# Head norm moved into the delta rule's steps, with a skewed output projection and router

### What does this kernel compute?

```python
o_fwd = _chunk_gated_delta_rule(q, k, v, g_f, beta_f)          # a scan over chunks
o_bwd = rev(_chunk_gated_delta_rule(rev(q), rev(k), rev(v), rev(g_b), rev(beta_b)))
o = jnp.swapaxes(o_fwd + o_bwd, 1, 2)
o = _rmsnorm(o, head_norm_w) * jax.nn.silu(z.reshape(B, T, H, Dh))     # head norm
o_delta = o.reshape(B, T, DELTA_WIDTH)
...
h = h + jnp.einsum('btc,cd->btd', jnp.concatenate([o_delta, o_pool], axis=-1), w_out)
xn = _rmsnorm(h, norm_ffn_w[i])
probs = jax.nn.softmax(jnp.einsum('btd,de->bte', xn, router_w).astype(jnp.float32), axis=-1)
gate, idx = lax.top_k(jnp.swapaxes(probs, 1, 2), cap)          # cap = 256
xg = xn[bidx, idx]
hh = jax.nn.silu(jnp.einsum('becd,edf->becf', xg, w_gate)) * jnp.einsum('becd,edf->becf', xg, w_up)
y = jnp.einsum('becf,efd->becd', hh, w_down) * gate[..., None].astype(xn.dtype)
out = _rmsnorm(h + jnp.zeros_like(xn).at[bidx, idx].add(y), norm_final_w)
```

### What was edited?

The head norm of the pair of tiles (8+p, 7-p) is computed in step p+10 of the delta rule, once both directions have finished them; the pairs 6 and 7 follow the last step. GpSimd squares, VectorE sums and scales, ScalarE takes the root as Exp(-0.5 Ln), TensorE transposes. In the projection's loop TensorE computes tile tc, transposes tile tc-1 and does the router of tile tc-2; its norm too uses Ln and Exp. The load of w_out is issued in the delta rule's last step. The copies of expert units change: unit 18 leaves PRE, the two copies of steps 13 and 15 go, and the projection issues four instead of three.

```diff
+        def pe_head(e, p):
+            for i, c in enumerate(CX):
+                e.wait_ge(S["on_v"], 6 * p + 5 + i)
...
+                for h in range(4):
+                    op = e.transpose(pb16(c.b3)[:, h * 128:(h + 1) * 128], OGB[i][:, h * 128:(h + 1) * 128], identb[:, :])
...
+        def act_head_rt(e, p):
+            e.wait_ge(S["on_v"], 6 * p + 2)
+            e.activation(out=HRS, in_=HSS, func=AF.Ln, bias=epsc[:, :], scale=1.0 / 128).then_inc(S["on_rt"], 1)
+            e.wait_ge(S["on_rt"], 2 * p + 1)
+            e.activation(out=HRS, in_=HRS, func=AF.Exp, scale=-0.5).then_inc(S["on_rt"], 1)
...
+        def dve_head(e, p):
+            e.wait_ge(S["on_rt"], 2 * p + 2)
+            for i, n in enumerate((8 + p, 7 - p)):
+                e.tensor_tensor(out=OACC[:, n, :, :], in0=OACC[:, n, :, :], in1=HRS[:, 4 * i:4 * i + 4].unsqueeze(2).to_broadcast([128, 4, 128]), op=ALU.mult).then_inc(S["on_v"], 1)
...
+        def pool_head(e, p):
+            e.wait_ge(S["do_acc0"], 5 * (p + 9))
+            e.wait_ge(S["do_acc1"], 5 * (p + 9))
+            for i, n in enumerate((8 + p, 7 - p)):
...
+                e.tensor_tensor(out=TMPO[:, :, :], in0=OACC[:, n, :, :], in1=OACC[:, n, :, :], op=ALU.mult).then_inc(S["on_sq"], 1)
...
# pe_delta, in each step (the other engines have calls like it)
+                    if t >= 10:
+                        pe_head(e, t - 10)
...
# pe_stage3
-            for tc in range(-1, NTC + 1):
+            for tc in range(NTC + 2):
...
+                if tc >= 2:
+                    t0 = tc - 2
+                    e.wait_ge(S["n2_cp"], 2 * t0 + 2)
...
+                if 1 <= tc <= NTC:
+                    t1 = tc - 1
+                    e.wait_ge(S["n2_v"], t1 + 1)
...
# pool_delta, last step (was in pool_stage3)
+                if t == NTC - 1:
...
+                    e.dma_start(out=WOUT[:, :, :], in_=wout_d.rearrange("(c p) n -> p c n", p=128)).then_inc(S["wo_in"], 16)
+            pool_head(e, 7)
...
-PRE = sorted([6, 18] + list(range(3, 2 * E, 2)))
+PRE = sorted([6] + list(range(3, 2 * E, 2)))
...
-PRE_DELTA = [1, 3, 5, 7, 9, 11, 13, 15]
-PRE_OUT = [3, 8, 13]
+PRE_DELTA = [1, 3, 5, 7, 9, 11]
+PRE_OUT = [1, 5, 9, 13]
```

More of the change, by code:

```diff
@@ L71 @@
 ds_m0 ds_m1 ds_s0 ds_s1 ds_b0 ds_b1 do_acc0 do_acc1
-on_v on_rt on_tr on_cp
-wo_in op_mm op_h n2_sq n2_rt n2_v n2_bf n2_tr n2_cp rt_lg rt_v rt_ex
+on_sq on_v on_rt on_tr on_cp
+wo_in op_mm op_h n2_sq n2_rt n2_v n2_bf n2_tr n2_cp rt_lg rt_v rt_ex rt_p
 wgu_in0 wgu_in1 wgu_in2 wd_in0 wd_in1 wd_in2 pre_done
@@ L269, in build_nc @@
         OT = view(OFF_B, [128, 4, T], BF16)
-        TMPO = view(OFF_A + 32 * K, [128, 4, 128], F32)
-        OGB = view(OFF_A + 34 * K, [128, 512], BF16)
+        TMPO = view(OFF_F + 27 * K, [128, 4, 128], F32)
+        OGB = [view(OFF_F + 25 * K + i * K, [128, 512], BF16) for i in range(2)]
+        HSS, HRS = small[:, 8:16], small[:, 16:24]
         WOUT = view(OFF_B + 16 * K, [128, 8, D], BF16)
@@ L474, in pe_delta @@
                         op.then_inc(S["du_pm" + c.d], 1)
+            pe_head(e, 6)
+            pe_head(e, 7)
+        def pe_head(e, p):
+            for i, c in enumerate(CX):
+                e.wait_ge(S["on_v"], 6 * p + 5 + i)
+                e.wait_ge(S["do_acc" + c.d], 5 * min(NTC, p + 10))
+                if p == 7:
+                    e.wait_ge(S["on_cp"], 14)
+                for h in range(4):
+                    op = e.transpose(pb16(c.b3)[:, h * 128:(h + 1) * 128], OGB[i][:, h * 128:(h + 1) * 128], identb[:, :])
+                op.then_inc(S["on_tr"], 1)
         def pe_dv(e, d_, t):
@@ L540, in pe_s1 @@
             e.wait_ge(S["ds_ek" + c.d], 2 * u + 1)
+            if u >= 10:
+                e.wait_ge(S["on_cp"], 2 * (u - 10) + 2)
             for h in range(4):
@@ L574, in pe_o2 @@
             op.then_inc(S["ds_o" + c.d], 1)
[L576 to L586, removed]
         def pe_stage3(e):
             e.wait_ge(S["wo_in"], 16)
-            for tc in range(-1, NTC + 1):
[L591 to L594, removed]
+            e.wait_ge(S["du_rv0"], 112)
+            e.wait_ge(S["du_pt0"], 160)
+            for tc in range(NTC + 2):
+                if tc < NTC:
+                    ts_ = slice(tc * 128, (tc + 1) * 128)
+                    if tc == 0:
+                        e.wait_ge(S["on_cp"], 16)
                     for half in range(2):
-                        pb = 2 * (t1 % 2) + half
-                        if t1 >= 2:
-                            e.wait_ge(S["op_h"], 2 * (t1 - 2) + half + 1)
+                        pb = 2 * (tc % 2) + half
+                        if tc >= 2:
+                            e.wait_ge(S["op_h"], 2 * (tc - 2) + half + 1)
                         for cc in range(8):
@@ L602, in pe_stage3 @@
                         op.then_inc(S["op_mm"], 1)
[L603 to L606, removed]
+                if tc >= 2:
+                    t0 = tc - 2
+                    e.wait_ge(S["n2_cp"], 2 * t0 + 2)
+                    if t0 >= 2:
+                        e.wait_ge(S["rt_ex"], t0 - 1)
+                        e.wait_ge(S["rt_v"], 2 * (t0 - 1))
+                    for dc in range(8):
+                        op = e.matmul(pf(6 + t0 % 2)[:, 0:16], XN2Ts[t0 % 2][:, dc, :], rws[:, dc, :], start=(dc == 0), stop=(dc == 7))
+                    op.then_inc(S["rt_lg"], 1)
+                if 1 <= tc <= NTC:
+                    t1 = tc - 1
+                    e.wait_ge(S["n2_v"], t1 + 1)
+                    if t1 >= 1:
+                        e.wait_ge(S["n2_cp"], 2 * t1)
                     else:
@@ L609, in pe_stage3 @@
                         e.wait_ge(S["ds_s1"], 16)
+                        e.wait_ge(S["du_rv1"], 112)
+                        e.wait_ge(S["du_pt1"], 160)
                     for dc in range(8):
-                        op = e.transpose(pf(4 + dc // 4)[:, (dc % 4) * 128:(dc % 4 + 1) * 128], XN2Fs[tc % 2][:, dc * 128:(dc + 1) * 128], ident[:, :])
+                        op = e.transpose(pf(4 + dc // 4)[:, (dc % 4) * 128:(dc % 4 + 1) * 128], XN2Fs[t1 % 2][:, dc * 128:(dc + 1) * 128], ident[:, :])
                     op.then_inc(S["n2_tr"], 1)
[L613 to L620, removed]
         def pe_topk(e):
-            e.wait_ge(S["rt_v"], 64)
+            e.wait_ge(S["rt_p"], 32)
             for tc in range(NTC):
@@ L822, in act_delta @@
                 if t < NTC:
+                    if t >= 10:
+                        act_head_rt(e, t - 10)
                     for c in CX:
@@ L831, in act_delta @@
                         e.activation(out=c.PP[1][:, :, 1, :], in_=vP(c.b1)[:, :, 1, :], func=AF.Copy).then_inc(S["du_pt" + c.d], 1)
+                    if t >= 10:
+                        act_head(e, t - 10)
                     for c in CX:
@@ L841, in act_delta, with act_head @@
                             e.activation(out=c.NTB[BLK[b], :, BLK[b]], in_=c.RB[1][BLK[b], :, :], func=AF.Copy).then_inc(S["du_pt" + c.d], 1)
+            for p in (6, 7):
+                act_head_rt(e, p)
+                act_head(e, p)
+        def act_head_rt(e, p):
[3 more added lines that the diff above has]
+            e.activation(out=HRS, in_=HRS, func=AF.Exp, scale=-0.5).then_inc(S["on_rt"], 1)
+        def act_head(e, p):
+            for i, c in enumerate(CX):
+                n = 8 + p if i == 0 else 7 - p
+                e.wait_ge(S["on_tr"], 2 * p + 1 + i)
+                e.wait_ge(S["ds_p0"], 2 * p + 18)
+                e.wait_ge(S["ds_p1"], 2 * p + 18)
+                e.activation(out=OT[:, :, n * 128:(n + 1) * 128], in_=pb16(c.b3)[:, 0:512].rearrange("p (a b) -> p a b", b=128), func=AF.Copy).then_inc(S["on_cp"], 1)
         def act_em(e, c, t):
@@ L857, in act_powers @@
             e.activation(out=c.PP[(j + 1) % 2], in_=vP(c.b1), func=AF.Copy).then_inc(S["du_pt" + c.d], 1)
[L859 to L869, removed]
         def act_stage3(e):
-            for tc in range(NTC + 1):
+            for tc in range(NTC + 2):
                 if tc < NTC:
@@ L879, in act_stage3 @@
                         e.wait_ge(S["n2_bf"], tc - 1)
-                        e.wait_ge(S["n2_rt"], tc - 1)
-                        e.wait_ge(S["n2_v"], 2 * (tc - 2) + 1)
+                        e.wait_ge(S["n2_v"], tc - 1)
                     e.activation(out=XN2Fs[b][:, :], in_=HB[tc % 4][:, :], func=AF.Square, accum_out=small[:, sc:sc + 1]).then_inc(S["n2_sq"], 1)
                     e.wait_ge(S["n2_sq"], tc + 1)
-                    e.activation(out=small[:, sc + 1:sc + 2], in_=small[:, sc:sc + 1], func=AF.Sqrt, bias=epsc[:, :], scale=1.0 / D).then_inc(S["n2_rt"], 1)
@@ L885, in act_stage3 @@
-                    e.wait_ge(S["n2_tr"], tc + 1)
-                    if tc >= 2:
-                        e.wait_ge(S["rt_lg"], tc - 1)
-                    for hb in range(2):
[L889 to L893, removed]
```

(115 more changed lines are left out.)

### What does the profiler show before the change?

The page is one execution under the profiler, slowest core; times in us unless marked ns, Lnnn a source line. Parts: engine busy times, 40 slices in busy tenths (PEclk is TensorE's granted clock), DMA queues, the critical chain, the costliest instruction groups (busy, mean ns, idle before and its releaser), DMA issues.

```text
span 2602.3 us, 43945 instructions; the slowest of 8 cores (2556.4 to 2602.3 us)
## 1 busy us (share of the span) xinstructions
PE 1616.5 (62%) x17028; PEld 1163.1 (45%) x17028; DVE 953.6 (37%) x1731; ACT 696.5 (27%) x1255; POOL 471.7 (18%) x455
## 2 busy tenths in 40 slices
PE   1444347387777787536871019987777777777760
PEld 1211123176666666414541017765555555555540
DVE  3456253354444444562228972211111111111113
ACT  4445243143334334313440002111111111111113
POOL 1022000153343344211110001111111111111000
PEclk9867668698888889757665559998888888888885
DMA  8668429716777766899999995999999999999957
GB/s 175 93 65 99 62 28 110 90 21 86 94 99 99 98 79 86 116 121 206 206 179 110 106 148 149 253 227 217 212 216 217 277 217 214 214 212 216 214 144 257
DMA packets 135337, 392.48 MB, mean 151 GB/s; under 512 B 5728, under 2 KB 12640, under 8 KB 130784
## 3 DMA queue, kind: packets, MB, share of 16 engines
q0 software_dynamic: 118288, 340.96, 78.3%
q1 hardware_dynamic: 16848, 48.73, 6.0%
HBM read 560.75 MB, written 144.70 MB: 271 GB/s over the span
## 4 chain that ended last, share of the span: by engine, by line
PE 50%; DVE 14%; DMA 12%; another core or an unknown queue 9%; issue 8%; ACT 6%; POOL 1%; SPq 0%; DVEq 0%; ACTq 0%; POOLq 0%
PE ps L687 13%; PE ps L667 7%; DMA h_rows<-arena,idx 5%; PE ps L328 5%; PE ps L526 3%; PE ps L511 3%; PE ps L601 3%; PE ps L510 3%; DVE arena L1177 3%; DVE arena L1181 3%; DMA arena<-w_in 3%; DMA arena<-x 2%; PE ps L619 2%; PE ps L482 1%
## 5 line engine op out<-in xcount | busy, mean ns | idle before, releaser
L687 PE MATMUL ps<-arena 128*128 128x256 bf16 x4096 | 534.7, 289 | 210.2 <-DVE arena L1238 163.9
L687 PEld LDWEIGHTS ps<-arena 128*128 128x128 bf16 x4096 | 419.4, 103 | 325.6 <-issue 221.9
L1238 DVE TENSOR_TENSOR arena<-arena,ps 128x256 bf16<-128x256 f32 x256 | 107.4, 420 | 508.3 <-ACT arena L918 508.3
L667 PE MATMUL ps<-arena 128*128 128x512 bf16 x1024 | 263.3, 385 | 0.0
L918 ACT ACTIVATE arena<-ps 128x256 f32<-128x256 f32 x256 | 97.1, 385 | 497.2 <-PE ps L687 497.2
L511 PE MATMUL ps<-arena 64*64 64x64 f32 x2560 | 173.3, 230 | 30.9 <-issue 30.9
L511 PEld LDWEIGHTS ps<-arena 64*64 64x64 f32 x2560 | 154.5, 146 | 30.0 <-issue 29.9
L510 PE MATMUL ps<-arena 64*64 64x64 f32 x2048 | 154.0, 238 | 22.3 <-issue 13.7
L328 PE MATMUL ps<-arena 128*128 128x512 bf16 x512 | 139.5, 441 | 43.9 <-DMA arena<-w_in 43.9
L510 PEld LDWEIGHTS ps<-arena 64*64 64x64 f32 x2048 | 135.2, 146 | 49.1 <-issue 45.4
L526 PE MATMUL ps<-arena 64*64 64x64 f32 x2560 | 121.8, 233 | 32.6 <-issue 28.5
(11 more groups left out here) (229 smaller groups left out, 2475.8 us busy)
## 6 DMA issues: line engine op xcount, KB each, us to landing
arena<-pre_gu POOLq DMA_DIRECT2D x17, 4096.0 KB, 58.5
pre_gu<-wg POOLq DMA_DIRECT2D x17, 2048.0 KB, 26.2
pre_gu<-wu POOLq DMA_DIRECT2D x17, 2048.0 KB, 48.0
pre_dn<-wd POOLq DMA_DIRECT2D x17, 2048.0 KB, 59.9
arena<-pre_dn POOLq DMA_DIRECT2D x17, 2048.0 KB, 58.3
arena<-wg POOLq DMA_DIRECT2D x15, 2048.0 KB, 58.2
arena<-wu POOLq DMA_DIRECT2D x15, 2048.0 KB, 70.7
arena<-wd POOLq DMA_DIRECT2D x15, 2048.0 KB, 82.0
```

The costliest lines, as they stand in the source:

```text
L667: op = e.matmul(pf(jc * 2 + half), HTT[:, fc, jc * 128:(jc + 1) * 128], WDN[u % 3][:, fc % 8, half * 512:(half + 1) * 512], start=(fc == 0 ...
L687: op = e.matmul(pf(hb)[:, gu * 256:(gu + 1) * 256], WGU[u % 3][:, gu, dc, (fc % 8) * 128:(fc % 8 + 1) * 128], XG[e_ % 2][:, dc, :], start= ...
L1238: e.tensor_tensor(out=HTT[:, fc, :], in0=SGs[fc % 2][:, :], in1=pf(4 + fc % 2)[:, 256:512], op=ALU.mult).then_inc(S["e_ht"], 1)
```

### What were the times without the change?

| | |
|---|---|
| time, median of 3 runs | 2613.16 us (2602.14 to 2619.24) |
| the profiled execution | 2605.58 us, span 2602.3 us (core 7, the slowest; 2556.4 to 2602.3) |
| PE busy | 1616.5 us (62%) |
| DVE, ACT, POOL busy | 953.6 (37%), 696.5 (27%), 471.7 (18%) us |
| queue q0 (issued by GpSimd) | 340.96 MB, 78.3% of 16 engines' span |
| chain that ended last | PE 50%, DVE 14%, DMA 12% |

### Did it help?

New time over old: 1.0125, so slower.

The changed kernel takes 2632.64 us (median of 21 runs, 2601.56 to 2672.0) against 2597.09 us (21 runs, 2572.44 to 2629.64): 1.0125 times the time of before, 95% interval 1.0091 to 1.0159. The profiled execution took 2623.11 us, its slowest core (5) 2621.4 us. Ratios compare undisturbed executions only (in a disturbed one the cores of one die show a lower clock, a longer time, or both); of two experiments (the old lists put back, and the new lists alone) the profiled execution was a disturbed one, so their stage times are rough.

The account below looks back on a forecast made before the run. The queue of weight transfers before the first expert was taken as the bound, so some 85 us saved in the chain become waiting; +10 +20 +20 us, less some overlap, gave about 2650 us, range 2575 to 2685.

Parts of the forecast that it names:

- the queue ends with the chain: Delta rule's end to first expert: weight transfers fall idle only at 1560 us, so shortening the engine chain alone moves nothing.
- 10 us for the delta rule: Steps 10 to 15: the moved head norm makes them an estimated 12 us longer; the delta rule ends 10 us later.
- 20 for the queue: Weight transfers after the delta rule: about 20 us more transfer time than before, counted from its later end.
- 20 for a unit read in float32: Experts: unit 18, no longer prepared, is read in float32; the DMA-bound experts lose about 20 us.
- an unnamed overlap: Whole kernel: "less some overlap", taken off the sum +10 +20 +20 without a size.
- five units instead of four and a bit: Copies after the delta rule: one dropped, one back in the projection; a unit is 6.3 MB, 54 us at 116 GB/s.
- six operations of 0.70 us in each of six steps: Delta rule steps 10 to 15: VectorE's cost of the head norm, estimated as 12 us longer there.
- The 40 us that the skewed projection should save: Output projection: TensorE busy 136 of 176 us; working a tile or two ahead should save most of the other 40.
- The other side: Transfers are stretched and shrink with the chain: 85 less 20 us gained, 2550 us; chance 0.2 for faster by over 1%.

Follow-up runs that it names:

- the old lists put back: Changed kernel with unit 18 prepared again, copies again at steps 13 and 15, three in the projection: 2635.5 us against 2614.51, ratio 1.0056.
- the new lists alone: Kernel before with unit 18 not prepared, no copies at steps 13 and 15, four in the projection: 2625.88 us against 2614.51, no usable ratio.

### Why was the prediction right, and where its terms were not?

The main cause: the change shortens a chain of engine work that runs beside a queue of weight transfers of the same length, and it leaves the queue as long as it was. The stretch from the end of the delta rule's steps to top-k became 102 us shorter (316.0 to 214.2 us), and TensorE then waits 102.9 us for the rows of the first expert, which lie behind the weights in the queue; before, that wait was 1.4 us. The fetch of these rows took 107 us from its issue to their use, and 5 us before. With each of top-k's maxima taken twice, which makes top-k 76 us longer, the time stayed (ratio 1.0152 to the kernel before, against 1.0125) and the wait shrank to 30.2 us: the chain has slack of that size, and all of the gain is in it. With one unit's copy moved from the projection into the delta rule, the wait halved (48.7 us) and the experts began 51 us earlier after the delta rule. What is left of the change is its price, ahead of the queue and behind it: 12 us net in the delta rule and 6 us in the experts, by medians over the cores of one execution each, with 2 us between. These 20 us or so are most of the measured 1.25% (32 us of 2597); the two profiled executions themselves differ by 17.5 us (2605.58 and 2623.11), so the rest isn't in these traces. The 12 us are rough, since the cores lie up to 44 us apart in the delta rule.

The step that the queue ends with the chain, and that shortening the chain alone moves nothing, was right. The prediction read it from three windows with a DMA share of 0.96 to 1.03 and one with 0.12 just as the experts start. That its total came so near is partly luck: it added 10 us for the delta rule, 20 for the queue and 20 for a unit read in float32, took off an unnamed overlap, and named 2650 us, some 37 us over its time of before. The stages gave 12, 2 and 6, and the first of these is the difference of two larger terms.

The queue itself was expected to end 20 us later, counted from the delta rule, because five units instead of four and a bit lie behind it; measured were 2 us. The count of before was too low: the copy of step 15, issued at 1061 us, still filled the queue after the delta rule. In the kernel before GpSimd stood 57.49 us until it could issue the load of w_out, some 40 of them after the last matmul that this load has to wait for (it ended at 1083.2 us):

```profile
1123.44 0.93 POOL L1406 DMA_DIRECT2D arena<-w_out  x1 [57.49 <-issue]
```

If that issue marks the end of the copy, 35 of its estimated 54 us lay behind the delta rule's end at 1088 us: more than four and a half units before, and five now, with w_out's load moved ahead.

The delta rule was expected to end 10 us later, and its steps do (12 us); but two terms made up that number, and both were mis-sized. The head norm was costed by VectorE's work, six operations of 0.70 us in each of six steps, 25 us, of which the prediction took 12 without saying why; it costs about 32 us (530.0 us against 497.5 with the kernel before given the same lists of copies, the latter a rough figure). Most of it is not VectorE's work but the order on GpSimd: the second square waits 12.94 us for VectorE to free the buffer, and the sums that TensorE needs stand behind it. With GpSimd's squares moved behind those sums the delta rule took 500.0 us, and the kernel 2593.86 us, a ratio of 1.0040 to the kernel before instead of 1.0125. Against the 32 stand 20 us that the prediction left out: the copies of steps 13 and 15 are gone, and a step with a copy in flight took 42.5 us where the same step without one took 26.7.

Unit 18 read in float32 was priced at 20 us, from experts 8 and 9. Those two did lose 20 (112 to 132 us), but the expert stage as a whole only 6, and with the unit prepared again it got the same 6 back: the other experts give part of it back (65.5 us each on average in the changed kernel, 66.4 before). The step that failed is the one from two experts to the stage. The 6 isn't a fixed price: with one copy moved into the delta rule the stage took 974.5 us with the same unit read in float32, and why stays open.

The 40 us that the skewed projection should save came about in size but not by the means given. The prediction read 176 us with 136 of TensorE's work, but that window is only a part: from its first matmul to top-k the stage took 220 us on core 7 of before (1156.26 to 1376.0), with 165.5 us of work, and takes 176 on core 5 now (1111.64 to 1288.0), with 133.4 us of work. So TensorE's idle time fell from 54 to 43 us, not to nothing; the other 32 us are the same matmuls at a higher clock, with a granted clock of 0.77 where it was 0.66. Of the projection's own matmuls (128x512, bf16) the median took 634 ns before and takes 379 now. That the head norm, in which TensorE worked 13 of 72 us at a clock of 0.50, the lower of its two levels, no longer comes ahead of the projection may be the reason; no run separates it. What idle time is left goes with VectorE's waits for tiles of x, which share the full DMA engines (1.02) with the weights; in the kernel before they were 16.0 us:

```profile
DVE arena L1178 <- DMA arena<-x: 81.7, 14, 8.9
```

That saving too, whatever its source, went into the wait for the queue.

The other side, that transfers would shrink with the chain, is refuted. From 1470 to 1520 us, with no engine beside them, they moved 115 GB/s, and during top-k 111; during top-k of the kernel before it was 116. The Trainium skill, in "HBM Reference", section "Specifications (TRN2)", gives a core about 358 GB/s of memory when both cores of a pair stream. A copy reads float32 and writes bf16, so 111 GB/s counted by its writes are an estimated 333 GB/s of traffic: this agrees with a queue that memory bounds, but doesn't show it, since no run here varied the number of cores.

### What carries over to other kernels?

Where two things of equal length run side by side, read how full the one is while the other works, and find where it runs empty: if that is just where the chain ends, a shorter chain buys nothing until transfers leave the queue, and lengthening a step of the chain shows the slack in one run. Work put into the gaps of a pipelined loop is priced by what it stands in front of on its engine and by the buffer it waits for, not by its own duration. Idle time of an engine is counted over the whole stage, with the granted clock beside it: busy time at another clock isn't the same work. And a resource left idle (here the DMA engines at 0.01 inside the delta rule) isn't free either: price what the work slows beside it before it is moved there.

### What did the runs show of the hardware?

A copy from memory to memory in flight slows the delta rule's steps, though their engines use no data of it: in the kernel before, over all cores, the steps in which a copy starts took 32 to 49 us (median 41), the others 24 to 32 (median 27.5), and with the copies of steps 13 and 15 left out the last step took 26.7 us on every core. Part of it stands in the chain of the changed kernel as stretches in which TensorE waits for nothing that the profile shows, in the step from 952 to 996 us, while the copy of step 11, issued at 935 us, runs or ends:

```profile
958.76 3.28 issue
967.92 2.94 issue
```

In the two steps after it, with the DMA engines empty, no such stretch is over 0.9 us. Another part is TensorE's clock: the same 582 matmuls took 31.7 us of work in that step, at a granted clock of 0.84, and 27.1 us in the next, at 0.95. What the copy takes from the engines isn't settled by these runs.

GpSimd can stand still at the issue of a transfer: 43.5 to 54.3 us on the eight cores at the load of w_out in the changed kernel with the old lists of copies, right behind an earlier copy, some 40 us in the kernel before, and not at all in the changed kernel, where the load is issued with the queue empty. Not every issue with transfers under way waits so: from 1105 to 1115 us the changed kernel issues nine in a row.
